# First transfers in the opening program, semaphore starts added by four engines, and ScalarE making the first block's high part

## The edit

SyncE issues five transfers in the opening program: the first weight block, the column constants, x tile 0, the second weight block and x tile 1. The first values of the flag semaphores are added by GpSimd, ScalarE, TensorE and VectorE, a quarter of the flags each; TensorE also adds the 2 to `w_used`, and ScalarE loads its table there. ScalarE makes `w_hi` of the first block, ahead of its wait for the columns and x. `first_two` waits for the second block and its banks only when it comes to that block's first product; the order of the matmuls is as before.

```diff
     def first_two(pe, g0, nk, x_hi, x_lo, job, x_flag, x_from=0, order=None):
-        for u in range(2):
-            pe.wait_ge(w_split, (g0 + u) * 2 + 2)
-            pe.wait_ge(*pair_free.at(job + u - 1))
         for q, k in enumerate(order or range(nk)):
-            pe.wait_ge(*x_flag.at(x_from + q + 1))
             for u in range(2):
+                if q == 0:
+                    pe.wait_ge(w_split, (g0 + u) * 2 + 2)
+                    pe.wait_ge(*pair_free.at(job + u - 1))
+                if u == 0:
+                    pe.wait_ge(*x_flag.at(x_from + q + 1))
...
         def _(sp):
-            sp.sem_inc(w_used, 2)
-            for f in flags:
-                sp.sem_inc(f.sem, START)
+            for b in range(2):
+                sp.dma_start(w_raw[:, b, :], wall[U1 + b, :, :]).then_inc(w_landed[b], 16)
+                if b == 0:
+                    sp.dma_start(cols[:, 0:N_COLS1], cols1).then_inc(cols_landed, 16)
+                sp.dma_start(res[:, b, :], x_t[:, b, :]).then_inc(x_landed[b], 16)
+
+        @block.gpsimd
+        def _(pool):
+            for f in flags[0::4]:
+                pool.sem_inc(f.sem, START)
+
+        @block.scalar
+        def _(act):
+            load_exp_ln()
+            for f in flags[1::4]:
+                act.sem_inc(f.sem, START)
+
+        @block.tensor
+        def _(pe):
+            pe.sem_inc(w_used, 2)
+            for f in flags[2::4]:
+                pe.sem_inc(f.sem, START)
+
+        @block.vector
+        def _(dve):
+            for f in flags[3::4]:
+                dve.sem_inc(f.sem, START)
...
     def front_sync(sp):
-        sp.dma_start(cols[:, 0:N_COLS1], cols1).then_inc(cols_landed, 16)
-        load_front(sp, 0)
-        for k in range(2):
-            sp.dma_start(res[:, k, :], x_t[:, k, :]).then_inc(x_landed[k], 16)
-        load_front(sp, 1)
         for k in range(2, 8):
...
     def front_gpsimd(pool):
         for b in range(19):
-            pool.wait_ge(w_landed[b % 2], 16 * (b // 2 + 1))
-            pool.wait_ge(w_used, b + 1)
-            nc.gpsimd.tensor_scalar(w_hi[:, b % 2, :], w_raw[:, b % 2, :], 1.0, 1.0, ALU.mult, ALU.mult
-                                    ).then_inc(w_split, 1)
+            if b:
+                pool.wait_ge(w_landed[b % 2], 16 * (b // 2 + 1))
+                pool.wait_ge(w_used, b + 1)
+                nc.gpsimd.tensor_scalar(w_hi[:, b % 2, :], w_raw[:, b % 2, :], 1.0, 1.0, ALU.mult, ALU.mult
+                                        ).then_inc(w_split, 1)
             pool.wait_ge(w_split, b * 2 + 1)
...
     def front_scalar(act):
-        load_exp_ln()
+        act.wait_ge(w_landed[0], 16)
+        nc.scalar.activation(w_hi[:, 0, :], w_raw[:, 0, :], ACT.Identity).then_inc(w_split, 1)
         act.wait_ge(cols_landed, 16)
```

## What the kernel has to compute

```python
def rms_norm(x, g):
    xf = x.astype(jnp.float32)
    y = xf * lax.rsqrt(jnp.mean(xf * xf, axis=-1, keepdims=True) + EPS)
    return (y * g.astype(jnp.float32)).astype(x.dtype)

def first_block(x, p, g_mix_pre, w_in, ...):
    h = x
    hn = rms_norm(h, g_mix_pre[i])
    proj = hn @ w_in[i]
    u = proj[..., :POOL_WIDTH]
    q, k, v = jnp.split(proj[..., POOL_WIDTH:], 3, axis=-1)
    ...
def reference(...):
    x = first_block(...)
    return second_block(x, ...)
```

## Baseline

| what | value |
|---|---|
| median time, 3 runs | 3013.03 us (3010.88 to 3013.66) |
| profiled execution, its own time | 3013.36 us |
| span of its profile | 3011.5 us |
| TensorE matmul busy | 2928.4 us, 97% |
| VectorE busy | 1529.3 us, 51% |
| ScalarE busy | 791.8 us, 26% |
| GpSimd busy | 887.3 us, 29% |
| TensorE share of the chain that ended last | 87% |
| TensorE busy tenths in the first of 40 slices | 7 |
| TensorE busy tenths in the 39 slices behind it | 9, but 8 in one |

### Its profile

One profiled execution on the slowest core, in us unless ns is written; L12 is line 12 of the kernel. 1 busy time (PEld: TensorE's weight loads), 2 busy tenths in 40 slices (PEclk: granted clock), 3 DMA queues, 4 the chain that ended last, 5 costly groups with the idle time before them and its releaser, 6 DMA issues.

```text
span 3011.5 us, 33555 instructions
## 1 busy us (share of the span) xinstructions
PE 2928.4 (97%) x13230; PEld 2331.5 (77%) x13230; DVE 1529.3 (51%) x1572; ACT 791.8 (26%) x1066; POOL 887.3 (29%) x469
## 2 busy tenths in 40 slices
PE   7999998999999999999999999999999999999997
PEld 5876676788888888678888866877887888888886
DVE  3639954634544554784342165555545333433356
ACT  2138953411222212331002043333013111111112
POOL 2330023133333333243333330300342333333331
PEclk9999999999999999999999999999999999999999
DMA  3121032112222222131313344431420111111111
GB/s 111 49 77 29 1 126 84 36 65 103 94 97 88 98 96 77 70 136 49 119 63 125 114 104 128 108 71 63 151 73 28 50 49 49 49 49 49 49 49 70
DMA packets 85014, 233.05 MB, mean 77 GB/s; under 512 B 19312, under 2 KB 27760, under 8 KB 84144
## 3 DMA queue, kind: packets, MB, share of 16 engines
q1 hardware_dynamic: 79616, 211.49, 21.5%
q10 hardware_dynamic: 5296, 20.19, 1.7%
HBM read 176.26 MB, written 28.05 MB: 68 GB/s over the span
## 4 chain that ended last, share of the span: by engine, by line
PE 87%; DVE 8%; issue 2%; ACT 1%; POOL 0%; DMA 0%; SPq 0%; DVEq 0%; ACTq 0%; POOLq 0%
PE ps L406 59%; PE ps L460 4%; PE ps L2448 3%; PE ps L2421 3%; PE ps L3091 3%; PE ps L1285 3%; PE ps L2462 2%; PE ps L805 1%; PE ps L2121 1%; DVE stick_sp L1026 1%; PE ps L2843 1%; DVE stick_sp_hi L1037 1%; PE ps L432 1%; DVE stick_a L1050 1%; PE ps L3143 1%
## 5 line engine op out<-in xcount | busy, mean ns | idle before, releaser
L316 POOL TENSOR_SCALAR w_hi<-w_raw 128x1024 fp32r<-128x1024 f32 x186 | 199.9, 1075 | 1655.4 <-PE ps L406 1082.1
L318 POOL TENSOR_TENSOR w_lo<-w_raw,w_hi 128x1024 fp32r<-128x1024 f32 x186 | 499.0, 2683 | 15.5
L406 PE MATMUL ps<-x_hi,w_hi 128*128 128x512 f32 x1104 | 341.4, 390 | 1.9 <-ACT mlp_rstd L1548 1.2
L406 PE MATMUL ps<-x_lo,w_hi 128*128 128x512 f32 x1104 | 339.9, 389 | 0.0
L406 PE MATMUL ps<-x_hi,w_lo 128*128 128x512 f32 x1104 | 339.9, 389 | 0.0
L406 PE MATMUL ps<-hidden_hi,w_lo 128*128 128x512 f32 x800 | 246.3, 389 | 0.0
L406 PE MATMUL ps<-hidden_lo,w_hi 128*128 128x512 f32 x800 | 246.3, 389 | 0.0
L406 PE MATMUL ps<-hidden_hi,w_hi 128*128 128x512 f32 x800 | 246.3, 389 | 0.0
L406 PEld LDWEIGHTS ps<-x_hi,w_hi 128*128 128x128 f32 x1104 | 206.7, 188 | 47.3 <-ACT mlp_rstd L1548 2.0
L406 PEld LDWEIGHTS ps<-x_lo,w_hi 128*128 128x128 f32 x1104 | 207.2, 188 | 43.2
L406 PEld LDWEIGHTS ps<-x_hi,w_lo 128*128 128x128 f32 x1104 | 207.2, 188 | 43.1
(11 more groups left out here) (446 smaller groups left out, 5154.2 us busy)
## 6 DMA issues: line engine op xcount, KB each, us to landing
w_raw<-wall SPq DMA_DIRECT2D x213, 512.0 KB, 3.3
ada_raw<-wada SPq DMA_DIRECT2D x48, 512.0 KB, 4.1
gates_scratch<-gate_out ACTq DMA_DIRECT2D x16, 512.0 KB, 2.6
gate_in<-gates_scratch SPq DMA_DIRECT2D x8, 1024.0 KB, 8.0
residual<-x_t SPq DMA_DIRECT2D x8, 512.0 KB, 7.8
residual<-x_t SPq DMA_DIRECT2D x2, 2048.0 KB, 9.6
emb_scratch<-emb_out ACTq DMA_DIRECT2D x8, 512.0 KB, 2.6
embedding<-emb_scratch SPq DMA_DIRECT2D x4, 1024.0 KB, 6.4
```

The lines of the kernel that those rows point to most:

```text
L316: nc.gpsimd.tensor_scalar(w_hi[:, slot, :], w_raw[:, slot, :], 1.0, 1.0, ALU.mult, ALU.mult).then_inc(w_split, 1)
L318: nc.gpsimd.tensor_tensor(w_lo[:, slot, :], w_raw[:, slot, :], w_hi[:, slot, :].bitcast(F32), ALU.subtract).then_inc(w_split, 1)
L406: last = nc.tensor.matmul(ps[:, banks + c, :], lhs, x[:, k0 + k, c * HALF:(c + 1) * HALF], start=k == 0 and n == 0, stop=k == nk - 1 and n ...
```

## Timing with the edit

New time over old: 0.9969, so close to no change.

| what | before | changed |
|---|---|---|
| median time, 14 runs each | 3012.98 us (3010.88 to 3017.35) | 3004.53 us (2999.43 to 3009.82) |
| ratio to before | | 0.9969, 95% interval 0.9963 to 0.9976 |
| profiled execution, its own time | 3013.36 us | 3003.79 us |
| span of its profile | 3011.5 us | 3002.0 us |

The kernel is faster by 0.31%, which is 9.3 us of 3013 (7.2 to 11.1 by the interval); the difference of the two medians is 8.5 us. The forecast was 3003.0 us. Single executions of one kernel lie up to 10 us apart, and their times go with the mean granted TensorE clock: of the 14 of the changed kernel the two fastest (2999.43 us) have 0.994 of full speed, the slowest (3009.82) 0.989.

A forecast was written before the change was run, and what follows sets the result against it. The prediction took the kernel to be bound by TensorE behind its first matmul. Its terms, 7.6 + 2.6 - 0.2 = 10.0 of 3013.0, gave 3003.0 us, with a range of 2999.5 to 3007.0 us.

The forecast's parts named there:

- That the gain stays won: Behind TensorE's first matmul at 20.87 us the kernel is bound by TensorE, so time won at the start stays won.
- The second weight block 7.6 us earlier: At the kernel's start, the second block's low part ends at 13.1 us instead of 20.66, so it comes 7.6 earlier.
- the four passes of the split: Chain to the second block's low part: 8.2 us from 12.44 to 20.66 before; now from 4.9 to 13.1.
- The opening program: Engines other than SyncE leave it by about 4 us: a quarter of 8 for the adds, and a table load.
- The second block's landing: Second weight block's transfer, issued near 2.7 us, takes 6.2 and lands by 8.9, about when GpSimd is ready.
- Six matmuls ahead of the second block, 2.6 us: With x's first low part there at 10, TensorE does six matmuls in 2.6 us before 13.1, saving 2.6 more.
- The 0.2 taken off for small waits: No new wait of weight expected anywhere in the changed start; 0.2 us deducted from the gain for small ones.
- The x tiles keep up: Last low part of x is ready at about 28.5 us, before TensorE reaches the last x tile near 32.5.

## Looking back

### Why the prediction held, and where its terms were off

The kernel became 9.3 us faster because the first transfers go out at 0.74 us instead of 8.54 and the engines leave the opening program at 5.5 us instead of 8.1. TensorE's start ahead of the second weight block adds the rest, 1.4 to 2.2 us. The first two are both needed. With the five transfers put back behind the opening program the third weight block's split, which waits for TensorE's last matmul on the first block, came at 40.09 us, and with all the semaphore adds on SyncE behind its transfers at 40.43; the changed kernel has it at 35.36 and the kernel before at 44.48. Each half without the other gives some 4 of the 9.1 us.

**That the gain stays won: right.** The forecast was that TensorE bounds all that follows, so that an earlier start is kept. The first matmul came 9.18 us earlier, the last matmul on the first block 9.12, and the whole kernel took 9.3 less over 14 runs (7.2 to 11.1). The last ten of the final scalings came 9.52 earlier in the profiled executions; that this agrees to 0.4 us is luck. In single executions the place of the third block's split doesn't decide the time: with the adds held until the first x tile had landed it came at 41.98 and the profile spans 3004.4 us at a mean granted clock of 0.994, with all adds on SyncE it came at 40.43 and the profile spans 3009.9 us at 0.990.

**The second weight block 7.6 us earlier: right in kind, 0.7 too much.** The forecast let the four passes of the split start at 4.9 us, when the first block has landed, and end at 13.1. They ended at 13.78 instead of the 20.66 of before, 6.9 earlier. Two pieces were mis-sized:

- The opening program. The forecast let the engines leave it at about 4 us, at a quarter of SyncE's time for the adds plus a table load. The block landed at 4.2 (0.74 + 3.5), but the engines left at 5.5. TensorE held them: its 28 adds start from 1.0 to 5.1 us, some 150 ns apart, where SyncE's come some 63 ns apart; the other three adding engines had made their last adds by 3.3. Without any transfer in the opening they left as late.
- The second block's landing. The forecast took 6.2 us from its issue, by 8.9. It went out at 2.13 and took 7.2 us, to 9.3. GpSimd had ended the first block's low part at 9.01 and then stood idle for 0.42 us. So in the profiled execution this landing ended last, and an opening that ends earlier would by itself have moved little or nothing there. With the columns first the block landed 6.1 us behind its issue, GpSimd went on without a wait at 8.98, and the opening was what counted; its low part still ended at 13.8, as the high part took 2.01 us and not 1.04.

From 5.54 to 13.78 are 8.2 us, the forecast's figure for the four passes, but partly by luck: the last two took 1.04 and 3.23 us where they had taken 1.67 and 2.67.

**Six matmuls ahead of the second block, 2.6 us: right in kind, the size too large.** TensorE started 2.1 us ahead of the second block's low part, not 3, as x tile 0 landed 6.4 us behind its issue where the kernel before had 4.6; the first low part of x was ready at 11.54 and not at 10. With both waits back ahead of the first matmul the third block's split was 1.44 us later, not 2.6: TensorE started 2.15 later and got 0.7 of it back, since fewer of its matmuls fell into the slow first stretch. The forecast took that stretch as a cost of the same size whenever it starts; from the first product on the second block to the last on the first, the same 84 matmuls took from 21.08 to 21.91 us in four of the runs.

**The sum.** The forecast's terms were 7.6 + 2.6 - 0.2 = 10.0. Measured, the second low part gives 6.9 and the matmuls ahead of it 2.2, as TensorE's work on the first two blocks took as long as before (23.52 and 23.46 us): 9.1 at the third block's split, 9.3 (7.2 to 11.1) by the runs. The 0.2 taken off for small waits had no row behind it, and nothing measured here is fine enough to show it.

**The x tiles keep up: right.** The last low part was ready at 29.5 us (28.24 + 1.27), and TensorE came to its last x tile at 33.7; the forecast had 28.5 and 32.5.

**What the small parts are worth.** With GpSimd making the first high part again the third block's split came at 35.22 instead of 35.36: ScalarE's pass gains nothing that one execution shows, since it takes 1.06 us as against 1.05 and stands at the same place of the chain. With the columns' transfer ahead of the weight block x tile 0 landed 4.4 us behind its issue and the first matmul came at 10.24, but the split came at 35.89. The first six matmuls were over early, and TensorE then waited for the second block's low part, 13.8 us in both. It could begin with that block 0.55 us sooner (13.83 instead of 14.38), and then lost 1.1 us to a slow first stretch that lasted until 19.6 us instead of 17.8.

### What to carry to other kernels

Look for what stands ahead of the first transfer: bookkeeping on the issuing engine delays everything behind it one for one, here by 7.8 us. Issue the transfers first, and spread the bookkeeping by what it costs on each engine: here 28 adds took TensorE 4.1 us and the other three 1.7 to 2.5, and all had to wait for TensorE. SyncE was through with its transfers at 3.1 us and idle until 5.3. Whether moving TensorE's adds to it pays was not tried; the wait of 0.42 us for the second landing says that in the profiled execution little would come of it alone. Follow an early gain to the next join of two chains; here x and the second weight block are ready within 2.3 us of each other, so pulling only x forward was worth 0.55 us at most.

### What the runs showed of the hardware

- Adds to a semaphore followed each other some 63 ns apart on SyncE (112 adds that start from 3.1 to 10.1 us with SyncE alone adding). With 28 on each of four engines they came some 150 ns apart on TensorE (1.0 to 5.1 us), 93 on VectorE (0.8 to 3.3), 78 on GpSimd (0.7 to 2.8) and 65 on ScalarE (27 records, 0.8 to 2.5). TensorE was the slow one in every run that spread the adds: in the changed kernel it ended its part at 5.3 us where the next slowest ended at 3.4.
- With a 24 KB transfer (128 rows of 192 bytes) queued behind a 512 KB block, the rate fell to 197 and 230 GB/s between 3.7 and 5.7 us; with it queued ahead of the block the same windows moved 352 and 356. The dip differs from run to run with the same queue: with all adds on SyncE the windows moved 263 and 332, and the x tile still landed 6.1 us behind its issue. The Trainium skill, "DMA: Bandwidth & Descriptors", section "Specifications", says that transfers under 512 bytes are done by read-modify-write, below line rate. The slower windows fit that; that this is the reason for the slow large packets around them is argued and not shown. The dip lay 2.5 us behind the first issue whether that was at 0.74 or at 5.51 us, so the start of the program is not its cause.
- GpSimd's one-input pass over 128x1024 took 1.05 us with VectorE idle (at 35.36 us in the changed kernel), and 2.01 where VectorE's two-input `x_lo` had been running for 1.3 us. Where both started at 9.43 us, GpSimd's took 1.04 and `x_lo` 2.11, as against 1.27 for a later `x_lo` with GpSimd idle: so at such a meeting it is not always GpSimd's pass that is stretched. The Trainium skill, "GPSIMD Engine Reference", section "8. Key points", says that GpSimd shares its interfaces to the memory on the chip with VectorE and contends with instructions of two such inputs; the trace agrees, with 2.01 us against 1.05. It is a part of why bringing x forward moved nothing of the weights.
- TensorE's first matmuls came 0.43 us apart and the later ones 0.23, though the rows give the granted clock as 1.00, its upper level, in both stretches. TensorE had been idle before. The slow stretch lasted 6.1 us in the changed kernel, 4.4 where both weight blocks were waited for, and 5.8 behind a gap of 0.69 us with the columns first. Such swings, of up to 0.8 us for the same 84 matmuls (21.08 and 21.91), are as large as the small parts of the change.
